# Joining the projection front and the attention stage without a barrier

**Profile.** One profiled execution on the slowest core, in us unless ns is written; L12 is line 12 of the kernel. 1 busy time (PEld: TensorE's weight loads), 2 busy tenths in 40 slices (PEclk: granted clock), 3 DMA queues, 4 the chain that ended last, 5 costly groups with the idle time before them and its releaser, 6 DMA issues.

```text
span 2520.9 us, 50498 instructions; the slowest of 8 cores (2505.7 to 2520.9 us)
## 1 busy us (share of the span) xinstructions
PE 2333.2 (93%) x17046; PEld 1214.9 (48%) x17046; DVE 1265.6 (50%) x1804; ACT 1622.9 (64%) x1959; POOL 230.7 (9%) x381
## 2 busy tenths in 40 slices
PE   6888884888999999999999999999989999899798
PEld 2433331555555555555555555555545555455343
DVE  4887873345444544454445444544454445444434
ACT  3888887997656765676567656765666566556211
POOL 1212211001000100010002000200010001000100
PEclk9999996999999999999999999999999999999999
DMA  9656754494443523352325333533243333333544
GB/s 181 151 126 146 155 134 150 102 173 112 118 115 102 168 87 100 93 168 85 101 91 170 88 98 91 169 93 101 85 143 93 93 105 123 112 95 89 163 126 134
DMA packets 315003, 304.33 MB, mean 121 GB/s; under 512 B 12804, under 2 KB 277636, under 8 KB 313768
## 3 DMA queue, kind: packets, MB, share of 16 engines
q1 hardware_dynamic: 307592, 275.78, 37.4%
q0 software_dynamic: 7072, 25.17, 6.7%
q10 hardware_dynamic: 96, 0.16, 0.0%
HBM read 275.88 MB, written 69.75 MB: 137 GB/s over the span
## 4 chain that ended last, share of the span: by engine, by line
PE 68%; ACT 6%; issue 4%; DVE 3%; DMA 2%; SPq 0%; POOL 0%; DVEq 0%; ACTq 0%; POOLq 0%
PE ps_f L991 24%; PE ps_o L905 15%; PE ps_f L1004 11%; PE ps_s L890 11%; ACT sb_PT L1090 4%; PE ps_f L963 3%; PE ps_s L991 2%; DMA out<-sb_hblk 1%; ACT sb_P L1085 1%; PE ps_s L1004 1%; DVE sb_PT L1154 1%; PE ps_t L981 1%; DVE sb_mix L1251 1%; DVE sb_oo L1165 0%; DVE sb_hblk L1237 0%
## 5 line engine op out<-in xcount | busy, mean ns | idle before, releaser
L1090 ACT ACTIVATE sb_PT<-ps_s,sb_farb 128x1024 bf16<-128x1024 f32 x759 | 849.5, 1119 | 491.9 <-PE ps_s L890 488.4
L991 PE MATMUL ps_f<-sb_mix,sb_wr 128*128 128x512 bf16 x2640 | 663.3, 381 | 7.4 <-DVE sb_actT L1305 2.3
L905 PEld LDWEIGHTS ps_o<-sb_Vt,sb_PT 128*128 128x128 bf16 x8192 | 539.5, 99 | 247.1 <-issue 60.8
L905 PE MATMUL ps_o<-sb_Vt,sb_PT 128*128 128x129 bf16 x8192 | 646.7, 222 | 10.1 <-DVE sb_oo L1165 6.8
L890 PE MATMUL ps_s<-sb_q,sb_kT 64*128 64x512 bf16 x1850 | 363.3, 388 | 51.1 <-DMA sb_q<-q_s 28.4
L991 PEld LDWEIGHTS ps_f<-sb_mix,sb_wr 128*128 128x128 bf16 x2640 | 219.0, 97 | 321.9 <-issue 131.1
L1004 PE MATMUL ps_f<-sb_wr,sb_actT 128*128 128x512 bf16 x1280 | 319.6, 381 | 0.0
L1154 DVE TENSOR_TENSOR sb_PT<-sb_P,sb_strip 128x1024 bf16<-128x1024 f32 x184 | 224.5, 1225 | 169.3 <-ACT sb_P L1085 154.3
L1299 DVE SCALAR_TENSOR_TENSOR sb_tg<-sb_tg,ps_f 128x512 f32<-128x512 f32 x165 | 113.2, 686 | 347.2 <-ACT sb_tg L1108 347.2
L315 PE MATMUL ps_pj<-sb_nT,sb_w_in 128*128 128x512 bf16 x1024 | 254.1, 388 | 22.8 <-ACT sb_Vt L387 15.4
L1237 DVE TENSOR_TENSOR sb_hblk<-sb_hblk,ps_f 128x512 f32<-128x512 f32 x176 | 120.4, 685 | 281.2 <-PE ps_f L1004 208.7
(11 more groups left out here) (115 smaller groups left out, 1770.9 us busy)
## 6 DMA issues: line engine op xcount, KB each, us to landing
sb_wr<-w_gate_b SPq DMA_DIRECT2D x88, 512.0 KB, 4.8
sb_wr<-w_up_b SPq DMA_DIRECT2D x88, 512.0 KB, 5.3
sb_wr<-w_down_b SPq DMA_DIRECT2D x80, 512.0 KB, 3.6
sb_xt<-x SPq DMA_DIRECT2D x32, 512.0 KB, 8.2
sb_wr<-w_out_b SPq DMA_DIRECT2D x32, 512.0 KB, 5.2
sb_hblk<-x SPq DMA_DIRECT2D x32, 512.0 KB, 4.5
out<-sb_hblk SPq DMA_DIRECT2D x32, 512.0 KB, 4.9
sb_A<-a_s SPq DMA_DIRECT2D x32, 256.0 KB, 3.8
```

The source lines that it names most:

```text
L905: m = pe.matmul(out_region(k, r), lhsT=k.PT[g % NPT][:, w, s * P:(s + 1) * P], rhs=k.Vt[:, kt, h, 0:129], start=(kt == 0 and r % 3 == 0), ...
L991: m = pe.matmul(bank, lhsT=w[:, j, f % 2 * P:(f % 2 + 1) * P], rhs=mix[:, j, :], start=(j == 0), stop=(j == DC - 1))
L1090: act.activation(out=k.PT[g % NPT][:], in_=slot(k, g)[:], func=AF.Exp, bias=k.farb[:, h, side:side + 1]).then_inc(k.s_p, 1)
```

**Starting point.**

| | us |
|---|---|
| median of 3 runs | 2523.53 |
| the profiled execution | 2522.28 |
| its span on the slowest core (core 3) | 2520.9 |
| TensorE matmuls busy | 2333.2 (93%) |
| ScalarE busy | 1622.9 (64%) |
| VectorE busy | 1265.6 (50%) |
| GpSimd busy | 230.7 (9%) |
| mean granted TensorE clock, core 3 | 0.978 |
| spans of the 8 cores | 2505.7 to 2520.9 |

**Reference program.**

```python
n = rms_norm(h, attn_norm_g)
q, k, v, xr, gr = split(n @ w_in)              # 512 columns each
# group A: 4 heads of differential attention, T5 bias by relative position
s1 = q1 @ k1.T * scale + bias; s2 = q2 @ k2.T * scale + bias
y_attn = rms_norm((softmax(s1) - lam * softmax(s2)) @ v, subln_g) * (1 - lambda_init)
# group B: width-4 convolution, then in both directions
r, i = sigmoid(block_diag(xc, w_r)), sigmoid(block_diag(xc, w_i))
log_a = -8 * r * softplus(-lam_lru)
a = exp(log_a); u = sqrt(-expm1(2 * log_a)) * (i * xc)
h_t = a_t * h_(t-1) + u_t                      # scan, forward and backward
y_lru = gelu(gr) * (h_fwd + h_bwd)
h = h + concat(y_attn, y_lru) @ w_out
h = h + (silu(n2 @ w_gate) * (n2 @ w_up)) @ w_down   # n2 = rms_norm(h)
out = rms_norm(h, final_norm_g)
```

**Change tried.** The barrier goes. Each engine waits by semaphores for just what it needs of the front: TensorE for the last kept queries, gates and sigmoids; the DMA queue of SyncE and GpSimd for all of it; VectorE for all of it at step 10. The last block's queries, which are the first four units' queries, are read from the buffers `st` in which the front leaves them, and the queries of later units are loaded into the same four buffers two units ahead. The strips are loaded in the front, over the space of the token tiles `xt` that are no longer needed, and VectorE copies their ends there. ScalarE leaves out the decays and roots of block 7 in the front: the first decay and root run before the first exponential, and the other six pieces one after each of the first six exponentials. The exponentials of the strips move from step 20 of the unit before to step 10 of their own unit. Tiles of the second stage are laid over `w_in`, so that both stages fit.

```diff
+def load_strip(k, sp, h): ...          # moved from sp_weave
+def front_over(k, engine):
+    engine.wait_ge(k.s_pj, NG * NB)
+    engine.wait_ge(k.s_g, 16 * NB)
+    engine.wait_ge(k.s_ri, 16 * NB)
+    engine.wait_ge(k.s_ix, 8 * NB)
+    engine.wait_ge(k.s_qk, 4 * NB)
+    engine.wait_ge(k.s_scan, 4 * NB)
+    engine.wait_ge(k.s_car, 4 * NB)
+    for c in range(4):
+        engine.wait_ge(k.d_st[c], 32 * NB)
+    for p in range(RING):
+        n = len(range(p, 4 * NB, RING))
+        engine.wait_ge(k.d_as[p], 16 * n)
+        engine.wait_ge(k.d_us[p], 16 * n)
+        engine.wait_ge(k.d_hs[p], 16 * n)
 def sp_front(k, sp):
...
+        if i == NB - 1:
+            sp.wait_ge(k.s_tr, NT)
+            sp.wait_ge(k.d_gv, 16)
+            for h in range(NH):
+                load_strip(k, sp, h)
 def act_front(k, act):
...
-    for i in range(NB + 1):
+    for i in range(NB):
...
+    def last_decays():
+        for m in range(4 * (NB - 1), 4 * NB):
+            decay(m)
+            yield m
+            root(m)
+            yield m
+    return last_decays()
 def dve_front(k, dve):
...
+        if i == NB:
+            for h in range(NH):
+                far_bias(h)
         if i:
             scan(m0)
 def sp_weave(k, sp):
     def load_q(u):
         h, qb = UNITS[u]
-        if u >= 2:
-            sp.wait_ge(k.s_s, NT * (u - 1))
-        sp.dma_start(out=k.q2[u % 2][:], in_=k.q_s[:, h, qb * TB:(qb + 1) * TB]).then_inc(k.d_q[u % 2], 16)
+        sp.wait_ge(k.s_s, NT * (u - 3))
+        sp.dma_start(out=k.st[u % 4][:], in_=k.q_s[:, h, qb * TB:(qb + 1) * TB]).then_inc(k.d_q[u % 4], 16)
...
-    load_q(0)
-    load_strip(0)
-    load_q(1)
-    for h in range(1, NH):
-        load_strip(h)
...
+    front_over(k, sp)
     load_lru(0)
...
-            if kt == 0 and 2 <= u + 1 < NU:
-                load_q(u + 1)
+            if kt == 0 and 4 <= u + 2 < NU:
+                load_q(u + 2)
 def pe_weave(k, pe):
...
-        if kt == 0:
-            pe.wait_ge(k.d_q[u % 2], 16 * (u // 2 + 1))
+        if kt == 0 and u >= 4:
+            pe.wait_ge(k.d_q[u % 4], 16 * (u // 4))
...
+    pe.wait_ge(k.s_qk, 4 * NB)
+    pe.wait_ge(k.s_gk, 4 * NB)
+    pe.wait_ge(k.s_ri, 16 * NB)
 def act_weave(k, act, last_decays):
...
+        if kt == 0 and u < NH:
+            act.wait_ge(k.s_farb, 2 * (h + 1))
         act.wait_ge(k.s_s, g + 1)
...
-    strip(0)
+    next(last_decays)
+    next(last_decays)
...
             exponentials(g)
+            next(last_decays, None)
             u, kt = divmod(g, NT)
-            if kt == 20 and u + 1 < NH:
-                strip(u + 1)
+            if kt == 10 and u < NH:
+                strip(u)
 def dve_weave(k, dve):
...
-    far_bias(0)
...
-            if u == 0 and kt == 20:
-                for h in range(1, NH):
-                    far_bias(h)
+            if g == 10:
+                front_over(k, dve)
 def build_nc():
...
-            nc.all_engine_barrier()
```

More of the change, by code:

```diff
@@ L253, in wait_kept, with load_strip @@
     pe.wait_ge({"X": k.s_xev, "V": k.s_vk, "K": k.s_kk, "G": k.s_gk, "Q": k.s_qk}[what], 4 * i + c + 1)
+def load_strip(k, sp, h):
+    src = bass.AP(tensor=k.gv_t, offset=h * GV_LEN, ap=[[1, P], [1, STRIP_W]])
+    sp.dma_start(out=k.strip32[:, h, :], in_=src).then_inc(k.d_strip[h], 16)
+def front_over(k, engine):
[13 more added lines that the diff above has]
+        engine.wait_ge(k.d_hs[p], 16 * n)
 def sp_front(k, sp):
@@ L542, in carry, with far_bias @@
         dve.tensor_copy(out=k.carry[:, c:c + 1], in_=k.U[:, m % RING, 0, W - 1:W]).then_inc(k.s_car, 1)
+    def far_bias(h):
+        dve.wait_ge(k.d_strip[h], 16)
+        for i, cc in enumerate((0, STRIP_W - 1)):
+            dve.tensor_copy(out=k.farb[:, h, i:i + 1], in_=k.strip32[:, h, cc:cc + 1]).then_inc(k.s_farb, 1)
     def keep_k(i, c):
@@ L734, in load_q @@
         h, qb = UNITS[u]
-        if u >= 2:
-            sp.wait_ge(k.s_s, NT * (u - 1))
-        sp.dma_start(out=k.q2[u % 2][:], in_=k.q_s[:, h, qb * TB:(qb + 1) * TB]).then_inc(k.d_q[u % 2], 16)
-    def load_strip(h):
-        src = bass.AP(tensor=k.gv_t, offset=h * GV_LEN, ap=[[1, P], [1, STRIP_W]])
-        sp.dma_start(out=k.strip32[:, h, :], in_=src).then_inc(k.d_strip[h], 16)
+        sp.wait_ge(k.s_s, NT * (u - 3))
+        sp.dma_start(out=k.st[u % 4][:], in_=k.q_s[:, h, qb * TB:(qb + 1) * TB]).then_inc(k.d_q[u % 4], 16)
     def load_lru(u):
@@ L793, in tiles @@
                 sp.dma_start(out=k.hblk[t % HR][:], in_=k.x_d[r0:r0 + P, :]).then_inc(k.d_h[t % HR], 16)
-    for c in range(4):
-        sp.wait_ge(k.d_st[c], 32 * NB)
-    load_q(0)
-    load_strip(0)
-    load_q(1)
-    for h in range(1, NH):
-        load_strip(h)
[L802 to L806, removed]
+    front_over(k, sp)
     load_lru(0)
@@ L854, in pool_weave @@
     own = Chain(k.s_psum)
+    front_over(k, pool)
     pool.memset(k.mhalf[:], -0.5).then_inc(k.s_eps, 1)
@@ L885, in scores @@
         last_scores[k.in_f[g]] = g
-        if kt == 0:
-            pe.wait_ge(k.d_q[u % 2], 16 * (u // 2 + 1))
+        if kt == 0 and u >= 4:
+            pe.wait_ge(k.d_q[u % 4], 16 * (u // 4))
         for w in range(2):
             rows = slice(w * 64, (w + 1) * 64)
-            m = pe.matmul(slot(k, g)[:, w, :], lhsT=k.kT[rows, h, kt * P:(kt + 1) * P], rhs=k.q2[u % 2][rows, :],
+            m = pe.matmul(slot(k, g)[:, w, :], lhsT=k.kT[rows, h, kt * P:(kt + 1) * P], rhs=k.st[u % 4][rows, :],
                           start=True, stop=True)
@@ L1065, in pe_weave, with act_weave @@
     k.end = k.step + 10
-def act_weave(k, act):
+def act_weave(k, act, last_decays):
     own = Chain(k.s_sq2)
@@ L1204, in keep_turned @@
                           scalar1=k.cst[:, CC_SG:CC_SG + 1], scalar2=None, op0=ALU.mult).then_inc(k.s_mixa, 1)
[L1206 to L1209, removed]
     def backward(u):
@@ L1390, in build_nc @@
         k.d_st = [sem("d_st%d" % i) for i in range(4)]
-        k.d_q, k.d_strip = [sem("d_q%d" % i) for i in range(2)], [sem("d_strip%d" % i) for i in range(NH)]
+        k.d_q, k.d_strip = [sem("d_q%d" % i) for i in range(4)], [sem("d_strip%d" % i) for i in range(NH)]
         k.d_lru = sem("d_lru")
@@ L1409, in build_nc @@
         k.Vt = left(st_kv, "Vt", [P, NT, NH, VW], BF16)
+        k.w_in = right(es, "w_in", [P, DC, D_IN], BF16)
+        k.xn = right(es, "xn", [P, 5 * D])
+        k.st = [right(es, "st%d" % i, [P, TB], BF16) for i in range(4)]
+        k.xt = [k.xn[:, i * D:(i + 1) * D] for i in range(XT)]
+        k.nb = [k.xn[:, 4 * D + i * 512:4 * D + (i + 1) * 512].bitcast(BF16) for i in range(2)]
+        k.strip32 = k.xn[:, 0:NH * STRIP_W].rearrange("p (h w) -> p h w", h=NH)
+        k.farb = k.xn[:, NH * STRIP_W:NH * STRIP_W + 2 * NH].rearrange("p (h w) -> p h w", h=NH)
         with contextlib.ExitStack() as st:
             k.wbd = right(st, "wbd", [P, 16, P], BF16)
-            k.w_in = right(st, "w_in", [P, DC, D_IN], BF16)
-            k.xt = [right(st, "xt%d" % i, [P, D]) for i in range(XT)]
-            k.nb = [right(st, "nb%d" % i, [P, D], BF16) for i in range(2)]
             k.nT = [right(st, "nT%d" % i, [P, DC, TB], BF16) for i in range(2)]
-            k.st = [right(st, "st%d" % i, [P, TB], BF16) for i in range(4)]
             k.stat = right(st, "stat", [P, 3 * NT])
@@ L1443, in build_nc, with over @@
             pe_front(k, pe)
-            act_front(k, act)
+            last_decays = act_front(k, act)
             dve_front(k, dve)
-            nc.all_engine_barrier()
         with st_kv, contextlib.ExitStack() as st:
-            k.strip32 = left(st, "strip32", [P, NH, STRIP_W])
-            k.farb = left(st, "farb", [P, NH, 2])
-            k.q2 = [right(st, "q2_%d" % i, [P, TB], BF16) for i in range(2)]
+            place = k.w_in[:].rearrange("p j n -> p (j n)")
+            used = 0
+            def over(n):
+                nonlocal used
+                used += n
+                return place[:, used - n:used]
+            k.PT = [over(1024).rearrange("p (w q) -> p w q", w=2) for i in range(NPT)]
+            k.P32 = [over(2048).bitcast(F32).rearrange("p (w q) -> p w q", w=2) for i in range(2)]
+            k.gfin = over(2048).bitcast(F32)
+            k.diff = over(1024).bitcast(F32).rearrange("p (s q) -> p s q", s=4)
+            k.on = over(512).rearrange("p (s q) -> p s q", s=4)
+            k.A2, k.U2, k.H2 = (over(1024).bitcast(F32) for i in range(3))
+            k.G2 = over(512)
+            k.tg = over(2048).bitcast(F32).rearrange("p (a q) -> p a q", a=2)
+            k.nb2 = [over(1024), right(st, "nb2", [P, D], BF16)]
             k.mix = [right(st, "mix%d" % i, [P, DC, TB], BF16) for i in range(2)]
-            k.PT = [right(st, "PT%d" % i, [P, 2, TB], BF16) for i in range(NPT)]
-            k.P32 = [right(st, "P32_%d" % i, [P, 2, TB]) for i in range(2)]
             k.oo = right(st, "oo", [P, 8, 129])
             k.rz = right(st, "rz", [P, 8, 1])
-            k.diff = right(st, "diff", [P, 4, P])
```

(8 more changed lines are left out.)

**Outcome.** New time over old: 0.9951, so close to no change.

The changed kernel takes 2513.45 us (median), against 2523.28 us for the kernel before on the same chip: 9.8 us less. The ratio is 0.9951 with a 95% interval of 0.9937 to 0.9965, that is between 9 and 16 us less. Executions in which the cores of one half of the chip ran at a lower granted clock (one of the changed kernel's five, 2644.34 us) are left out of all ratios, and where only two times are left, these are given without an interval. In the profiled execution the slowest core has a span of 2512.4 us; it is core 6 now, and the eight spans lie between 2495.7 and 2512.4 us. The mean of the eight spans fell from 2514.4 to 2504.1 us, that is by 10.3 us.

A forecast was written before the change was run, and what follows sets the result against it. ScalarE was taken to set the pace on both sides of the join; removing its 11.45 us idle, at best 13 us with half-clock loss regained, was taken as 12 us: 2511.5 us, 8 times in 10 between 2508.5 and 2516.

The forecast's parts named there:

- What comes behind shifted as a whole: Stages after the join: all waits there are relative, so later stages move earlier as a whole; no size given.
- The idle time is the gain: Join of front and attention: the gain is ScalarE's idle time before the first exponential, 11.45 us.
- The decays between exponentials cost and save nothing: First exponentials: remaining decays and roots, some 14 us of ScalarE's time, are not saved, only put between exponentials.
- the first exponential at once after the first decay and root: Join: last sigmoid and queries ready by about 404 us; first exponential at about 409.5 us instead of 435.85.
- steps stretched at TensorE's half clock: First exponentials: half clock stretched three steps to 1.5 us, some 1.7 us in all; at best regained, at worst stays.
- The way to no gain: First unit: TensorE stays at 0.5 clock, 1.53 us a step; 25 steps cost 13 us, about 2524 us; within 0.2%: 0.06.

**Why the prediction was right.**

**Main cause.** Before, ScalarE ran the last decay's root, then stood idle for 9.11 to 11.78 us (mean of eight cores 10.45, on the slowest 11.45) until the first strip and its bias column had come, and only then began the exponentials. The change takes that idle time away. From the start of the last sigmoid to the exponential of step 20 of the first unit it took 53.99 us before and 43.71 after (means of eight cores), a gain of 10.28 us, and the mean span of the cores fell by 10.3. What comes behind shifted as a whole, as the prediction had it. The forecast was 2511.5 us, 12 us less; measured were 2513.45 us, some 10 less.

**The idle time is the gain: right.** With strips, queries and the barrier all out of the way and the decays run in one piece before the exponentials, the interval was 43.19 us and the time 0.9946 of before: the whole gain. With the strips alone loaded after the front it was 53.18 us (0.9985 of before), with the queries alone loaded again 51.08, with the barrier alone put back 48.72 (0.9964). All three had to go: any one of them left in place kept 5.5 to 10.0 us of the 10.8.

**The decays between exponentials cost and save nothing: right to within 0.7 us.** The prediction counted them as the same ScalarE time in another place. Run in one piece they give 43.19 us, interleaved 43.71, and interleaved without the wait for late queries (with the strips loaded a block's stores earlier) 42.50. So the order by itself saves a little: a decay and its root took 4.76 us in one piece, and 4.55 us with two exponentials of 1.00 us between (6.55 less 2.00). ScalarE's decays on core 3 of the kernel before, then on core 6 of the kernel after:

```profile
404.22 1.33 ACT L421 ACTIVATE sb_A<-sb_R,sb_cst 128x513 f32<-128x513 bf16 x2
...
408.98 1.32 ACT L421 ACTIVATE sb_A<-sb_R,sb_cst 128x513 f32<-128x513 bf16 x2
```

```profile
418.32 1.32 ACT L450 ACTIVATE sb_A<-sb_R,sb_cst 128x513 f32<-128x513 bf16 x2
...
424.87 1.32 ACT L450 ACTIVATE sb_A<-sb_R,sb_cst 128x513 f32<-128x513 bf16 x2
```

They can be mixed at no cost since decays, roots and exponentials follow each other without a table load: the last one on ScalarE, 1.28 us long at 402.63 us, comes right behind the last sigmoid. The Trainium skill, ScalarE: Activation LUTs, What ACT_TABLE_LOAD costs, gives 1283 ns for the load and about 1380 ns of drain beside it; the trace agrees with the first and shows no such gap, for the sigmoid before the load ends at 402.62 us and the decay behind it starts at 403.93.

**The step that was sized too large: the first exponential at once after the first decay and root.** The prediction put it at about 409.5 us, with the last queries ready by 404. On the slowest core they were ready at 409.7 us (407.21 and 2.48). On five of eight cores ScalarE waited 0.31 to 2.98 us for the first scores, 1.17 us in the mean of all eight, because the last queries were late: VectorE could not overwrite the staging buffers before the gates were stored from them, and waited 17.55 us for that on the slowest core. The cause is the new place of the strip loads, just ahead of those stores on the same queue. Time from issue to landing, on the slowest core of after (380 to 412 us) and then of before (385 to 405 us); columns: issue, queue, operation, count, KB each, median us to landing:

```profile
sb_xn<-gv_scr SPq DMA_DIRECT2D x4, 576.5 KB, 12.9
...
g_s<-sb_st SPq DMA_DIRECT2D x4, 128.0 KB, 14.4
```

```profile
g_s<-sb_st SPq DMA_DIRECT2D x4, 128.0 KB, 2.4
```

The gates landed 14.4 us after their issue, against 2.4 us in the kernel before. With the strips issued a block's stores earlier they landed after 1.8 us, the wait was gone on all cores, and the interval was 42.50 us, which shows the cause. The Trainium skill, DMA: Bandwidth & Descriptors, Queues, rings and completion order, says that each DMA engine takes the descriptors of a ring in order; the landing times agree.

**The other sizes.** The prediction read the idle time on one core, 11.45 us, where the mean is 10.45. It took 0.5 us as regained from steps stretched at TensorE's half clock: up to the exponential of step 20, steps longer than 1.0 us cost 1.4 us before and 1.0 us after (means of eight cores), so 0.4 came back. Some 0.6 us it did not have, the 0.2 us that each of three interleaved decays and roots saves. So 10.45 + 0.4 + 0.6 - 1.17 makes the 10.3 that were measured. The forecast of 12 was about 2 too much, within its range; that it is not further off is in part luck, as the saving that it did not have made up for half of the wait that it did not have.

**The way to no gain: it did not come.** The prediction's rival was that TensorE, fed only every 3.4 us, is left at the lower clock through the first unit. The granted clock was 0.50 while scores came between decays (414 to 430 us), 0.53 from 430 to 436 and 1.00 from 436 us on, on the slowest core. Only two steps on each core were longer than 1.0 us, at most 1.53.

**What to carry to other kernels.**

At the join of two stages, list every input of the first instruction of the new stage and when it arrives: the time is set by the latest, so taking out one wait is worth only its distance to the next. Here the strips alone held the start back by 10.0 us, the queries alone by 7.9 and the barrier alone by 5.5; taking out the strips' wait and no other was not run, and would by these numbers be worth some 2 to 3 us (10.0 to 10.8 less 7.9), an estimate. Work that must be done by the same engine can stand before or between the new work with nearly the same result (within 0.7 us here); what counts is that the engine never stands idle. A load that is brought forward stands in front of whatever is issued behind it on its queue: ask which of those stores hands back a buffer that somebody waits for.

**What had not been expected.**

Bringing 2.3 MB of strips forward (four loads of 576.5 KB) was free at neither of the two places tried: ahead of the gate stores they cost up to 3 us on a core by late queries, and one step earlier they took those 3 us away and gave ScalarE 4.8 us more in the decays of that block, by stores that handed back their buffers late.

The cores of one execution reach the end of the front at quite different times, 393.78 to 404.34 us in the kernel after, and which core is the last changes from run to run (four executions of it took 2511.31 to 2514.06 us, with cores 7, 0, 6 and 3 the last). So the slowest core's span moves by microseconds with no change in the code, and a change of this size is better read from a local interval on all eight cores than from the span of one.
